# Decoder layer on one core: front with a second raw weight buffer and roots a step ahead; the scan's end with y_att and y_s in thirds of tokens and the branch projection's steps spread over it

**Trace summary.** The page is one execution under the profiler, slowest core; times in us unless marked ns, Lnnn a source line. Parts: engine busy times, 40 slices in busy tenths (PEclk is TensorE's granted clock), DMA queues, the critical chain, the costliest instruction groups (busy, mean ns, idle before and its releaser), DMA issues.

```text
span 2106.4 us, 34859 instructions
## 1 busy us (share of the span) xinstructions
PE 1973.8 (94%) x14301; PEld 1886.9 (90%) x14301; DVE 984.7 (47%) x1941; ACT 763.1 (36%) x1642; POOL 241.3 (11%) x358
## 2 busy tenths in 40 slices
PE   5999999999989999999999899999999769969997
PEld 4899999999989999999999889669999659969997
DVE  5213676535465354443337684013555455454423
ACT  6223444313353333333655223115556532132202
POOL 1001111100001010112212100001211111100000
PEclk9999999999999999999999999999999879989998
DMA  7211332311112121212255784764545635554422
GB/s 224 85 42 52 93 93 83 93 46 46 43 34 67 40 67 42 85 47 90 87 171 197 238 259 140 271 226 135 170 152 161 218 87 179 185 171 134 143 84 105
DMA packets 171742, 257.18 MB, mean 122 GB/s; under 512 B 20229, under 2 KB 115269, under 8 KB 171557
## 3 DMA queue, kind: packets, MB, share of 16 engines
q1 hardware_dynamic: 149328, 187.97, 28.6%
q0 software_dynamic: 22256, 66.98, 9.4%
HBM read 188.13 MB, written 66.76 MB: 121 GB/s over the span
## 4 chain that ended last, share of the span: by engine, by line
PE 82%; DVE 6%; DMA 5%; ACT 4%; issue 3%; SPq 0%; DVEq 0%; POOL 0%; ACTq 0%; POOLq 0%
PE bank L2315 20%; PE bank L2316 20%; PE bank L2317 20%; PE bank L2515 3%; PE bank L2488 2%; PE bank L2471 2%; PE bank L2730 2%; PE bank L2619 1%; PE bank L2449 1%; DMA acc<-acc_T 1%; DMA gate<-y_T 1%; DVE w_lo L1781 1%; DMA kvring<-in_cache_win_kv 1%; PE bank L2774 1%; DMA sums<-sum_T 1%
## 5 line engine op out<-in xcount | busy, mean ns | idle before, releaser
L2315 PE MATMUL bank<-w_hi,hT_hi 128*128 128x256 f32 (+1 forms) x1848 | 536.0, 290 | 1.3 <-issue 1.3
L2316 PE MATMUL bank<-w_lo,hT_hi 128*128 128x256 f32 (+1 forms) x1848 | 523.8, 283 | 0.0
L2317 PE MATMUL bank<-w_hi,hT_lo 128*128 128x256 f32 (+1 forms) x1848 | 523.1, 283 | 0.0
L2315 PE MATMUL bank<-hT_hi,w_hi 128*128 128x352 f32 x1344 | 448.9, 334 | 6.3 <-DVE acc L2162 5.6
L2317 PE MATMUL bank<-hT_hi,w_lo 128*128 128x352 f32 x1344 | 437.1, 325 | 0.0
L2316 PE MATMUL bank<-hT_lo,w_hi 128*128 128x352 f32 x1344 | 436.6, 325 | 0.0
L2315 PEld LDWEIGHTS bank<-w_hi,hT_hi 128*128 128x128 f32 (+1 forms) x1848 | 349.0, 189 | 3.0 <-issue 1.6
L2317 PEld LDWEIGHTS bank<-w_hi,hT_lo 128*128 128x128 f32 (+1 forms) x1848 | 349.8, 189 | 0.7
L2316 PEld LDWEIGHTS bank<-w_lo,hT_hi 128*128 128x128 f32 (+1 forms) x1848 | 348.8, 189 | 1.2
L2315 PEld LDWEIGHTS bank<-hT_hi,w_hi 128*128 128x128 f32 x1344 | 256.0, 190 | 20.2 <-issue 7.7
L2316 PEld LDWEIGHTS bank<-hT_lo,w_hi 128*128 128x128 f32 x1344 | 257.0, 191 | 0.5
(11 more groups left out here) (433 smaller groups left out, 2935.7 us busy)
## 6 DMA issues: line engine op xcount, KB each, us to landing
w_raw<-in_w_in SPq DMA_DIRECT2D x96, 512.0 KB, 5.0
kvring<-in_cache_win_kv SPq DMA_DIRECT2D x98, 256.0 KB, 4.7
feat_T<-fstage POOLq DMA_DIRECT2D x40, 528.0 KB, 4.1
fstage<-feat_T SPq DMA_DIRECT2D x16, 528.0 KB, 4.2
xc<-feat_T SPq DMA_DIRECT2D x8, 1024.0 KB, 5.8
sums<-sum_T SPq DMA_DIRECT2D x32, 256.0 KB, 4.4
o_rows<-obuf POOLq DMA_DIRECT2D x48, 132.0 KB, 2.0
mo<-o_rows SPq DMA_DIRECT2D x24, 264.0 KB, 3.5
```

The lines of the kernel that those rows point to most:

```text
L2315: pe.matmul(out, xh(k), wh(k), start=(k == 0), stop=False)
L2316: pe.matmul(out, xh(k), wl(k), start=False, stop=False)
L2317: ins = pe.matmul(out, xl(k), wh(k), start=False, stop=(k == nk - 1))
```

**Starting point.**

| | us |
|---|---|
| three runs | 2099.61, 2109.62, 2099.29 |
| median | 2099.61 |
| the profiled execution | 2108.26 |
| its span | 2106.4 |
| TensorE busy in it | 1973.8 (94%), 14301 instructions |
| VectorE busy | 984.7 (47%) |
| ScalarE busy | 763.1 (36%) |
| GpSimd busy | 241.3 (11%) |
| mean granted clock of TensorE | 0.966 |

**Computes.**

```python
h = _rmsnorm(x, norm_in_w)
u = h @ w_in                      # z, x/B/C, dt, q/k/v of 3 head groups, gates
y_ssd = _ssd_branch(...)          # conv, chunked scan of 128 tokens, RMSNorm
y_att = o_att * jax.nn.silu(z_att)      # dilated window attention
y_mem = _mem_attn(q_mem, mem_kv) * jax.nn.silu(z_mem)   # 256 memory tokens
merged = (gates[:, :, 0] * (y_ssd @ w_br_ssd) + gates[:, :, 1] * (y_att @ w_br_att)
          + gates[:, :, 2] * (y_mem @ w_br_mem))
y = _rmsnorm(x + merged @ w_out, norm_f_w)
```

**Patch.**

**Front.** Chunks 1 and 3 get a raw buffer of their own in `soft` (`raw(n)`), with a semaphore count of their own, so that chunk n's load waits for the low part of chunk n-2 instead of n-1. `soft` no longer holds token rows; there are five row buffers instead of six, one of them in `fraw_a`. `norm_v` of row i+1 stands before `norm_x` of row i. The first loads come in another order (memory row, transposing constant, second row, then the norm weights), and the steps of chunks 0 to 3 stand earlier in `between`.

```diff
     def row_step(i):
 
-        return [("norm_v", i)] + [("norm_h", i - 1)] * (i >= 1) + [("norm_a", i + 2)] * (i < 9) + [("norm_l", i - 2)] * (i >= 2) + [("norm_x", i)]
+        return [("norm_h", i - 1)] * (i >= 1) + [("norm_v", i + 1)] * (i < 10) + [("norm_a", i + 2)] * (i < 9) + [("norm_l", i - 2)] * (i >= 2) + [("norm_x", i)]
 
     T, E, turn = (lambda n, t: ("tok", n, t)), (lambda n, t: ("mem_out", n, t)), (lambda n: ("turn", n, 0))
     L = lambda n: ("low", n)
-    between = {0: [("load0", 0)], 2: [("split0", 0)], 3: [("low0", 0), ("load0", 1), T(k0, 0)], 4: [T(k0, 1), E(k0, 0), ("split0", 1)],
-               5: [("low0", 1), E(k0, 1), T(k1, 0)], 6: [turn(k0), T(k1, 1), E(k1, 0)], 7: [E(k1, 1), ("turned", k0), ("split", k0)],
-               8: [L(k0), ("dt_w",), T(v0, 0), turn(k1)], 9: [("turned", k1), T(v0, 1), E(v0, 0), ("split", k1)],
-               10: [("norm_h", 10), ("norm_l", 9), ("norm_l", 10), L(k1), E(v0, 1)]}
-    sched += [("norm_a", 0), ("norm_a", 1)]
+    between = {0: [("load0", 0)], 1: [("load0", 1)], 2: [("split0", 0)], 3: [("low0", 0), ("load0", 2), T(k0, 0)],
+               4: [T(k0, 1), E(k0, 0), ("split0", 1)], 5: [("low0", 1), ("load0", 3), E(k0, 1), T(k1, 0)],
+               6: [turn(k0), T(k1, 1), E(k1, 0), ("split", k0)], 7: [L(k0), E(k1, 1), ("turned", k0), T(v0, 0)],
+               8: [turn(k1), T(v0, 1), E(v0, 0), ("split", k1), ("load0", 4)], 9: [L(k1), ("turned", k1), E(v0, 1), T(v1, 0), ("dt_w",)],
+               10: [("norm_h", 10), ("norm_l", 9), ("norm_l", 10), E(v1, 0), ("split", v0)]}
+    sched += [("norm_a", 0), ("norm_v", 0), ("norm_a", 1)]
     for i in range(11):
...
-    sched += [T(v1, 0), T(v1, 1), E(v1, 0), ("split", v0), L(v0), ("dt",), E(v1, 1), ("split", v1), L(v1), ("dt_out",)]
+    sched += [T(v1, 1), L(v0), ("dt",), E(v1, 1), ("split", v1), L(v1), ("dt_out",)]
...
-            if slot < 5:
-                return soft[0:m, slot - 3, :, :].rearrange("p k c -> p (k c)")
-            return fwide[0:m, 1, 0:D]
+            return fwide[0:m, 1, 0:D] if slot == 3 else fraw_a[0:m, 3:3 + D]
...
+            return soft[:, :, :, :].rearrange("p a k c -> p (a k) c") if n in (1, 3) else w_raw[:, :, :]
+
+        def raw_landed(n):
+
+            if n in (1, 3):
+                return s_wodd, 32 + 16 * (n + 1)
+            return s_w, 32 * (n // 2 + 1 if n < 4 else n - 1)
...
@@ -1100,9 +1189,9 @@
                     i = s[1]
                     if i == 0:
                         load_x(0)
-                        sp.dma_start(normw[:, 0, :], io["mem_norm_w"].partition_broadcast(P)).then_inc(s_const, 16)
                         sp.dma_start(con[:, 0:P], io["const"][:, 0:P]).then_inc(s_const, 16)
                         load_x(1)
+                        sp.dma_start(normw[:, 0, :], io["mem_norm_w"].partition_broadcast(P)).then_inc(s_const, 16)
                         load_x(2)
...
-                elif s[0] in ("load0", "split"):
+                elif s[0] in ("load0", "weights"):
                     n = s[1] if s[0] == "load0" else s[1] + 2
-                    if n >= n_chunks:
+                    if n >= n_chunks or s[0] == "weights" and n < 5:
                         continue
-                    if n >= 1:
-                        sp.wait_ge(s_wlo, n)
+                    if n >= 2:
+                        sp.wait_ge(s_wlo, n if n > 4 else n - 1)
                     for i, src in enumerate(wsrc(n)):
-                        sp.dma_start(w_raw[:, 4 * i:4 * i + 4, :], src).then_inc(s_w, 16)
```

```diff
-NXIN = 6
+NXIN = 5
 N_MEM_FILL, N_TAIL_FILL = 8, 2
 FILL_MERGE, FILL_KEYS, FILL_SOFT, FILL_VALUES = 3.75, 2.25, 1.25, 1.75
+P1_AHEAD = 3
 PASSES = ((1, 4),)
+YA_ROWS = (slice(0, 3), slice(3, 6), slice(6, 8))
+YA_SLOT = (0, 1, 2, 0, 1, 2, 0, 1, 0)
+N_YA = len(YA_SLOT)
+YB_SLOT = (0, 1, 2, 0, 3, 1, 2, 0, 3)
+P1_SCAN, P1_STATE, P1_SAMPLE, P1_LAST = 18, 4, 10, 4
...
-        sched += x
+    core += [[("ssd_st",)], [("ssd_sy",)], [("ssd", NB, 4)], [("ssd", NB, 5)], [], [], []]
+    n_gate = 5 * (NB - 2) + 1
+    steps = gate_steps(len(fill_src))
+    last_gate = len(chunks) - 1
+    f00, f01, f02, f10, f11, f12 = [x[:1] for x in steps[-6:]]
+    steps[-6:] = [f00, f10, f01, f02, f11, f12 + [("split", last_gate)]]
+    sched += spread(core[:n_gate], steps)
+
+    def behind(step, groups, items):
+
...
+        if i < 3:
+            steps[-1].append(("split", n))
+    parts = [(core[n_gate:n_gate + 1], 0), (core[n_gate + 1:n_gate + 11], P1_SCAN), (core[n_gate + 11:n_gate + 17], P1_STATE)]
+    parts += [(core[n_gate + 17:n_gate + 43], P1_SAMPLE), (core[n_gate + 43:], P1_LAST)]
+    done = 0
+    for groups, k in parts:
+        sched += spread(groups, steps[done:done + k])
+        done += k
+    sched += [("ssd", NB, 6)] + [("ybl", g) for g in range(3)]
+    for step in steps[done:-6]:
+        sched += step
+    b00, b01, b02, b10, b11, b12 = steps[-6:]
+    sched += b00 + [("yb", 0), ("ybl", 3), ("ybl", 4)] + b01 + b10 + [("yb", 1), ("ybl", 5), ("yb", 2), ("ybl", 6)]
+    sched += b02 + [("yb", 3), ("ybl", 7)] + b11 + [("yb", 4), ("ybl", 8), ("yb", 5), ("yb", 6)] + b12 + [("yb", 7), ("yb", 8), ("split", n)]
+    g = last_gate
+    behind(("ssd", NB - 4, 4), 0, [("yal", k) for k in range(3)])
+    behind(("feat", g, 1, 0), 0, [("ya", 0)])
+    behind(("ssd", NB - 4, 6), 0, [("ya", 1), ("yal", 3)])
+    behind(("ssd", NB - 3, 4), 0, [("ya", 2), ("yal", 4), ("yal", 5)])
+    behind(("feat", g, 1, 1), 0, [("ya", 3), ("ya", 4)])
+    behind(("feat", g, 1, 2), 0, [("yal", 6), ("ya", 5)])
+    behind(("ssd", NB - 2, 1), 0, [("p1g", 0, 0), ("yal", 7), ("ya", 6), ("p1g", 0, 1)])
+    behind(("ssd", NB - 2, 2), 0, [("ya", 7), ("yal", 8)])
+    behind(("p1", g + 1, 0, 0, 0), 0, [("ya", 8), ("low", g)])
     for i in range(4):
         n = chunk("p2", 2 * i, "w_br_ssd", CW * i)
         sched += [("p2", n, f, j) for f in range(2) for j in range(3)] + [("split", n)]
@@ -345,6 +381,13 @@
         while at < len(sched) and sched[at][0] == "low":
             at += 1
         sched.insert(at + (sched[at][0] == "turn" if at < len(sched) else 0), ("low", s[1]))
+    for n in [s[1] for s in sched if s[0] == "split"]:
+        at = sched.index(("split", n))
+        left = P1_AHEAD if n + 2 < len(chunks) and chunks[n + 2][0] == "p1" else 0
+        while left and sched[at - 1] != ("low", n - 1):
+            at -= 1
+            left -= sched[at][0] in ("tok", "feat", "p1", "p2", "out")
+        sched.insert(at, ("weights", n))
...
+                    if g >= 3:
+                        sp.wait_ge(s_yal, ya_last(YA_SLOT[g], g))
+                    sp.dma_start(ya_slot(g), yT[8 + rows.start:8 + rows.stop, :, THIRD * j:THIRD * j + THIRD].rearrange("k p n -> p k n")).then_inc(s_kv[YA_SLOT[g]], 16)
...
+                    if ft == 0:
+                        gates_stored(sp)
+                    elif br:
...
+                    g = s[1]
+                    act.wait_ge(s_pj, gates_read[g // 3])
+                    act.wait_ge(s_kv[YA_SLOT[g]], kv_loads(YA_SLOT[g]) + ya_loads(YA_SLOT[g], g + 1))
+                    act.activation(ya_part(yAh, g), ya_slot(g), ACT.Copy).then_inc(s_yah, 1)
...
-                        pe.wait_ge(s_yal, KT8 + KT8)
-                        pe.wait_ge(s_tle, 4)
+                    if s[0] == "p1" and u < n_act_proj + 6:
+                        pe.wait_ge(s_yal, 3 * s[4] + 2 + s[3])
+                    if s[0] == "p2" and chunks[n][1] + s[2] == 0:
+                        pe.wait_ge(s_yal, N_YA + 3 * s[3] + 3)
```

134 lines of the change are left out of this document (70 added, 64 removed).

**Effect.** Faster: a run takes 0.99% less time than it did.

| | before | after |
|---|---|---|
| median of the runs (4 each) | 2101.40 | 2083.01 |
| ratio, with its 95% interval | | 0.9901 [0.9879, 0.9923] |
| span of the profiled execution | 2106.4 | 2083.2 |
| TensorE busy | 1973.8 | 1976.8 |
| mean granted clock | 0.966 | 0.969 |

What follows compares the result with a forecast made beforehand. TensorE was taken to bound the kernel; 13.7 us at the front and 20 at the scan's end (70.3 less 38.6 of new waits and 11.7 of half rate) sum to 33.7, so 2099.6 becomes 2066 us, range 2036 to 2092.

Steps and rivals of the forecast that it cites:

- The front: Ahead of chunk 4: TensorE's waits of 9.36 us and the half rate with them go, a gain of 13.7 us.
- The waits of the scan's end: From scan block 6 to the thirds of y_s: eight new waits of TensorE, 38.6 us together.
- block 7, second state part: Chunk 54's split now stands between the scan's product and its readout, a wait of 7.4 us.
- samples' decay: Wait of 1.76 us before, with one projection step more ahead of it: 3.7 us.
- the eight samples: No idle before with three projections for each, now 1.2: a wait of 4 us, bounds 0 and 12.
- sample output: After the samples: chain of 12.3 us, of which TensorE's four steps ahead cover 7.7, a wait of 4.6 us.
- thirds of y_s: Thirds 1 and 2 of y_s, at the end of the scan's end: a wait of 2.4 us.
- Half rate: At the scan's end: 16 us before; after, six waits at 2.8 would be 16.8, taken as 11.7.
- The first (waits overlap): Scan's end: new waits overlap instead of adding, some 15 us of 50.3 stay, gain 69, time 2031; chance 0.22.
- The second (the front bound by arrival): Front stays bound by the loads' arrival: gain 5 there, 25 in all, time 2075; chance 0.10.
- The third, slower: Scan's end: y_att parts at six places hold the scan, 22 us slower, 2122, deciding from 8 us a place; chance 0.06.
- The fourth: Block 6's decays wait as long as before: scan gains 6, front 13.7, time 2080; chance 0.12.

Runs made afterwards that it cites:

- c1_best: Changed kernel with chunk 54's copy and low half behind block 7's second state part, one-store gate wait, and y_att parts 6, 7 behind block 6's decays: 2076.40, ratio 0.9866.
- e3_split_later: Changed kernel with copy and low half of chunk 54's weights moved behind the second state part of scan block 7: ratio 0.9877 to the kernel before.
- h2_long: Kernel before with four waits put into the output projection, each for four small loads one after the other: ratio 1.0156 to the kernel before.
- e1_front: Kernel before with the front's part of the change alone: ratio 0.993 to the kernel before.
- f2_roots: Kernel before with the roots a row ahead and nothing else: ratio 0.9987 to the kernel before.
- h1_short: Kernel before with four waits put into the output projection, each for one small load: ratio 1.0049 to the kernel before.
- e2_scan: Changed kernel with the front of the kernel before: ratio 0.9958 to the kernel before.
- f1_buffer: Changed kernel with each row's root again right before its scaling, second raw buffer and new chunk order kept: ratio 0.9911 to the kernel before.
- g1_p2gate: Changed kernel with the last branch's first gate and sum loaded once their own store is through, not all eight: ratio 0.9898 to the kernel before.
- e4_sample18: Changed kernel with 10 branch projection steps over the scan and 18 over the samples instead of 18 and 10: ratio 0.9915 to the kernel before.
- e5_ahead0: Changed kernel with the branch projection's weight loads issued at their split, as before, instead of three steps sooner: ratio 1.0009 to the kernel before.

**Why the prediction was half right.**

**The front, right.** 13.7 us were forecast and 13.6 came; chunk 4 at about 68 is 67.94, and no wait stands between. The sum held by its parts: 9.0 of waits went (9.36 forecast), and 5.2 of busy time for the same work (4.3 forecast). That it came out within 0.1 is luck: in four profiles with the old front chunk 4 begins between 79.25 and 81.79, in eight with the new one between 66.78 and 69.56, in the mean 12.9 us sooner. The first projection is at 27.12 instead of 26.4, and between 26.22 and 28.25 in the relatives. The first scaling now waits for the memory norm's weights, 2.40 us here and 0.80 in `c1_best`, which I had not walked. The scaling of row 1 begins at 16.57; that it could not come before 15.9 was too strict, as `c1_best` has it at 15.66.

**The waits of the scan's end, six of eight right within 1 us.**

| place | forecast | measured |
|---|---|---|
| block 6, decays | 8 | 7.25 and 0.40 |
| block 6, second state part | 4 | 3.73 |
| block 7, second state part | 7.4 | 7.57 |
| samples' decay | 3.7 | 2.07 and 1.87 |
| the eight samples | 4 | 0.64 |
| sample output | 4.6 | 4.20 |
| last gate | 4.5 | 4.67 |
| thirds of y_s | 2.4 | 0 |
| not named | | 0.63, 1.32, 1.42 |
| start of `p2` | none | 4.29 |

38.6 were forecast and 40.1 came. In block 7 the terms were right too: 3.3 of chain, 1.91 of copy and 2.29 of low half are 7.5, with the eviction hidden beside the copy as forecast; `e3_split_later` gets only 3.15 back because that eviction shows again. The start of `p2` was left out: I ended my walk there and did not follow SP's wait for the last store.

**Half rate, the step that failed.** The sum took 16 us before and 11.7 after, a gain of 4.3. By the clock it is 22.5 and 25.9 up to `p2`, so 3.4 more and not less. That measure is rough, since the clock is low in the waits too (in `h2_long` 0.11 times 109.78 would be 12.1 where 7.0 were lost). The busy time for the same work is better. From block 6 to `p2` it rose from 181.22 to 184.18, though 12 matmuls, 1.9 us, had gone ahead of it, so by 4.9, and from `p2` to the end by 1.3. TensorE's idle time fell by 18.6 and rose by 2.4 behind `p2` (4.29 new, but 0.88 and 1.30 of before went), so it fell by 16.2, where 54.3 less 38.6, 15.7, was forecast. 16.2 less 6.2 is 10.0, and that is what came instead of 20. So the idle term held, and the term for half rate, "behind six of these at 2.8 would be 16.8, ... I take 11.7", taken from the 16 of before, had the wrong sign: 6.2 more instead of 4.3 less. For before I took the long groups one by one, 16, though rows 1 gave 23. For after I counted six waits and took off a third, because a wait gives the next engine time; ten waits of over 1.2 us stand there. A long wait that is cut into several short ones did not pay less.

It was not chance alone. From block 6's first transposes to `p2`, five profiles with the old scan's end (before, `e1_front`, `f2_roots`, `h1_short`, `h2_long`) have TensorE busy for 181.2, 177.9, 175.7, 177.8 and 178.4 us, five with the new one (after, `e2_scan`, `f1_buffer`, `g1_p2gate`, the changed kernel again) for 184.2, 182.6, 182.8, 181.1 and 183.1, with 1.9 us of work less. In the mean that is 6.5 us more for the same work, beside 18.8 less of idle time, and 12.3 us gained there. The largest single piece lies behind the samples' decays:

```profile
1741.04:1754.40 13.36, 13.36 (x73) 12.44 (x73) 4.46 (x10) 2.29 (x11) 0.00 (x0) 0.51 0.22 68
```

```profile
1719.34:1741.47 22.13, 20.14 (x181) 18.50 (x181) 12.13 (x21) 9.07 (x28) 5.26 (x4) 1.00 0.62 193
```

In the changed kernel TensorE runs 13 us at half rate behind the two waits of 2.07 and 1.87, and the other four profiles with the new scan's end have the same, at a clock of 0.50 to 0.52. `e1_front`, whose stretch is the second row, has the old order and one wait of 1.76 at that place and keeps the full clock; so do `f2_roots`, `h1_short` and `h2_long`, and of the five only the kernel before has 0.81. So some 6.5 us here against 1 in the mean is most of the 6.5 us more. Why two short waits cost 6.5 us here each time, and in `h1_short` 1.7 once and nothing three times, is not settled: here small matmuls (32 columns) stand around them and there dense projections, but `e4_sample18`, which changed that mixture, decided nothing, and a wait among small matmuls alone was not tried.

**The two places on the Trainium skill.** By the Trainium skill ("DMA: Bandwidth & Descriptors", Why small descriptors are slow) each packet has a fixed cost; I had estimated from it some tenths of a microsecond more for a third of tokens in short rows. The loads of y before, in rows of 4224 bytes, and after, in rows of 1408 (KB each, median us from issue to landing):

```profile
acc<-y_T SPq DMA_DIRECT2D x7, 528.0 KB, 6.9
...
acc<-y_T SPq DMA_DIRECT2D x5, 528.0 KB, 4.7
...
acc<-y_T SPq DMA_DIRECT2D x4, 352.0 KB, 6.3
```

528 KB landed in 4.7 us instead of 6.9 (in the buffer `yraw` in 4.2 instead of 5.0), but the smaller parts of 352 KB took 6.3. Such medians differ by more than the tenths in question, so the rows show no price and can't exclude one that small. The second place is clearer. The Trainium skill ("ScalarE: Activation LUTs", What ACT_TABLE_LOAD costs) adds a drain to each switch of tables. The trace does not agree: the sample output's wait is 4.20, near the 4.6 by the trace and not the 6.0 by that rule, and in the changed kernel the root begins (1827.26) where its table load ends (1825.97, 1.28 us long).

**The rivals.** The first (waits overlap) did not come: all but two of the named waits are there, those of the eight samples and of the thirds of y_s. The second (the front bound by arrival) neither. The third, slower, needed 8 us at each place of y_att; the worst is 7.25. It was nearer than its chance of 0.06 said: `e5_ahead0`, one number away, is 1.0009, with two waits of over 12 us, 13.48 and 12.20, at block 6 and at block 7. The fourth did not come, though its time, 2080, is nearer to 2083 than mine, for another reason.

**What to carry to other kernels.**

Walk each engine's queue through the new order: it gave six of its eight waits within 1 us, and it must not end where the edit ends, as the next stage's first load may stand behind the last store. Price half rate from TensorE's busy time for the same work, over the whole stretch and more than one profile, not from one place behind one wait, and do not count on several short waits losing less than the long one they replace. And where a load is moved ahead by some steps, ask what on its queue it jumps over: three steps of 2 us decided 12 us of a load's issue beyond SP's own lateness, and the whole gain.

**What the runs showed of the hardware.**

The same instructions with the same waits ran at different clocks in different executions. The stretch from the state's transposes to the samples took 26.54 us at a clock of 0.81 in the kernel before and 22.13 at 1.00 in `e1_front`, where nothing in its list of steps differs:

```profile
1733.16:1759.70 26.54, 24.78 (x180) 22.89 (x180) 12.48 (x21) 9.05 (x28) 5.29 (x5) 0.81 0.52 161
```

`h1_short` and `h2_long` took 22.1 us for it too. So the half rate of one stretch in one profile is good to about 4 us. The short waits in dense projections left the next matmul at full rate (0.36 us), though behind one of the four the clock fell within 2 us all the same. The long ones made it slow (0.55), and the clock was back 3 us after three of them and 5 us after the fourth (`h2_long`).
